# A fused attention and pooling block on 8 cores: the own tokens' pooling sums made among the scale pieces, another order behind the last head, and the shift product on four 32-column tiles

### What does this kernel compute?

```python
# shift, scale, gate = SiLU(cond) @ W_ada + b_ada   (c for latents, c_ctx for context)
hx = rms_norm(x, norm_g) * (1 + scale) + shift
hc = rms_norm(ctx, norm_g) * (1 + scale_c) + shift_c
u, g_pool, q_a, kv_a, g_mla, m_pool, m_mla = split_in(h @ w_in)
# pooling: four channel groups, windows 2/4/8/16 over the tokens
out = ((mean over window of u) - u) @ w_pool * pool_scale
# attention: q from rms_norm(q_a) @ w_qb, keys and values from rms_norm(c_kv) @ w_kvb,
# a rotary key shared by 16 heads; 1024 latent + 256 context keys, one softmax
y_pool = (pool_out * silu(g_pool)) @ w_proj_pool
y_mla  = (attn_out * silu(g_mla)) @ w_proj_mla
y = (sigmoid(m_pool + b) * y_pool + sigmoid(m_mla + b) * y_mla) @ w_out
x = rms_norm(x + gate * y, final_g)
```

### What does the change do?

The stream begins with the first `x` piece, ahead of the scale pieces, with the halo rows `xh` and the window matrix `win` loaded early. The first token's norm, the scaled own rows, their high and low parts, all window sums (24 matmuls of 512 columns in place of 48 of 256) and the turned own rows are made between the scale pieces and kept unscaled in SBUF (`ws`, `hT`); the gain is applied from there, for two groups in the token loop and for the other two ahead of the heads. The first two token tiles are turned there too, with 68 + 24 filler matmuls in place of 32 between the pieces. The last shift piece is used one token tile later; the low part of `qa` moves from GpSimd to VectorE. The product of shift and `wkv` has four 32-column tiles of the array in place of one with two columns. Behind the last head the two sums of the gate move from step 15 to the tail, the order of the pieces `mm`, `pm` and `wo` and of the splits and merges is another, and the split of `pm` 6 moves from GpSimd to VectorE. The diff is cut to what bears on this.

```diff
 STEP_UNITS = [[("gm", 0)], [("mix", 0), ("gp", 0)], [("gp", 1)], [("gm", 1)], [("pp", 0)], [("pp", 1)],
               [("mp", 0)], [("pm", 0), ("pm", 1)], [("gm", 2)], [("mp", 1)], [("gm", 3)], [("pm", 2)], [("pm", 3)],
-              [], [("mm", 0)], [("pm", 4), ("gate", 0), ("pm", 5), ("gate", 1)]]
-TAIL_UNITS = [("mm", 1), ("pm", 6), ("pm", 7), ("wo", 0)]
+              [], [("mm", 0)], [("pm", 4), ("pm", 5)]]
+TAIL_PIECES = [("mm", 2), ("mm", 3), ("pm", 6), ("wo", 0), ("pm", 7), ("wo", 1), ("wo", 2), ("wo", 3)]
 HALVED = ("mm", 0)
-UNIT_PIECES = {"gm": 2, "gp": 2, "mp": 2, "mm": 2, "pp": 2, "pm": 1, "mix": 1, "wo": 4, "gate": 0}
+UNIT_PIECES = {"gm": 2, "gp": 2, "mp": 2, "mm": 2, "pp": 2, "pm": 1, "mix": 1, "wo": 4}
...
 GATE_AFTER = {("gm", 3): 0, ("pm", 2): 1, ("pm", 3): 2, ("mm", 0): 3}
 GATE_STEPS = (11, 12, 13, 14)
 LATE_STEP = 12
...
-                ("x", 2), ("shift", 2), ("x", 3), ("shift", 3), ("x", 4), ("qa", 0), ("u", 0), ("qn", 0),
+FIRST_PIECES = [("x", 0), ("scale", 0), ("scale", 1), ("scale", 2), ("scale", 3), ("x", 1), ("shift", 0), ("x", 2),
+                ("shift", 1), ("x", 3), ("shift", 2), ("x", 4), ("shift", 3), ("qa", 0), ("u", 0), ("qn", 0),
                 ("qn", 1), ("qr", 0), ("u", 1), ("kb", 0), ("u", 2), ("u", 3)]
 def stream_order():
     pieces = list(FIRST_PIECES)
-    for units in STEP_UNITS + [TAIL_UNITS]:
+    for units in STEP_UNITS:
         for kind, n in units:
             pieces += [(kind, n * UNIT_PIECES[kind] + j) for j in range(UNIT_PIECES[kind])]
             if (kind, n) in GATE_AFTER:
                 pieces.append(("gate", GATE_AFTER[kind, n]))
-    return pieces
+    return pieces + TAIL_PIECES
...
+            sp.dma_start(ident[:], k.ident).then_inc(const_in, 16)
             for p in PIECES:
+                if p == ("scale", 0):
+                    sp.dma_start(xh[0:HALO_ROWS, :], k.xh).then_inc(halo_in, 16)
                 if p == ("scale", 2):
-                    sp.dma_start(ident[:], k.ident).then_inc(const_in, 16)
                     sp.dma_start(wkv[:], k.wkv).then_inc(kv_in, 16)
-                if p == ("shift", 3):
-                    sp.dma_start(xh[0:HALO_ROWS, :], k.xh).then_inc(halo_in, 16)
                 if p == ("qr", 0):
                     sp.dma_start(kcs[:], k.kcs).then_inc(tab_in, 16)
                     sp.dma_start(cinv[:], k.cinv).then_inc(tab_in, 16)
...
             nc.gpsimd.memset(ones[:], 1.0).then_inc(ones_rdy, 1)
             pool.wait_ge(ones_rdy, 1)
             nc.gpsimd.memset(xhH[HALO_ROWS:P, :].bitcast(F32), 0.0).then_inc(xh_zero, 1)
+            pool.wait_ge(const_in, 16)
+            pool.dma_start(win[:], k.win).then_inc(win_in, 16)
             pool.wait_ge(xh_zero, 1)
             pool.wait_ge(wgL_rdy, 4)
             for j in range(4):
                 pool.wait_ge(wgH_rdy, 5 + j)
                 nc.gpsimd.tensor_tensor(wc[:, q, 1, :], wg[:, q, :], wc[:, q, 0, :].bitcast(F32), ALU.subtract
                                         ).then_inc(wgL_rdy, 1)
-            pool.wait_ge(xrH_rdy, 1)
-            pool.dma_start(win[:], k.win).then_inc(win_in, 16)
-            nc.gpsimd.tensor_tensor(xrL[:], xr[:], xrH[:].bitcast(F32), ALU.subtract).then_inc(xrL_rdy, 1)
-            low(("qa", 0))
             low(("u", 0))
             low(("u", 1))
...
+                act.wait_ge(win_ps, kt + 1)
+                copy(ws[:, :, kt, :], window_sums(kt)).then_inc(win_act, 1)
+            def gained_window(pair, kt):
+                if pair == 0:
+                    act.wait_ge(win_act, KT // 2)
+                    act.wait_ge(win_dve, KT // 2)
+                else:
+                    act.wait_ge(gtL_rdy, KT)
+                nc.scalar.activation(gtH[pair][:, :, kt, :], ws[:, 2 * pair:2 * pair + 2, kt, :], ACT.Identity,
+                                     scale=gain[:, kt, 0:1]).then_inc(gtH_rdy, 1)
...
+            def weights_high(j):
+                act.wait_ge(wg_rdy, j + 1)
+                q = slice(j * QKT, (j + 1) * QKT)
+                copy(wx[:, q, 0, :], wg[:, q, :]).then_inc(wgH_rdy, 1)
+            square(0)
+            root(0, 1, 1)
+            turned_x(0)
+            square(NKT)
+            root(NKT, 1, 2)
+            act.wait_ge(xr_rdy, 1)
+            copy(xrH[:], xr[:]).then_inc(xrH_rdy, 1)
+            rows = slice(0, HALO_ROWS)
+            act.wait_ge(xh_rdy, 1)
+            copy(xhH[rows, :], xh[rows, :]).then_inc(xhH_rdy, 1)
+            turned_x(1)
+            window_out(0)
             turned_x(2)
+            window_out(2)
+            square(1)
+            root(1, 1, 3)
+            ada_rows(0)
             turned_x(3)
-            square(0)
-            square(1)
-            root(0, 2, 2)
+            window_out(4)
+            ada_rows(1)
+            window_out(6)
+            weights_high(0)
+            weights_high(1)
+            ada_rows(2)
+            weights_high(2)
+            ada_rows(3)
+            weights_high(3)
             for t in range(2, NKT):
                 if t in SHIFT_AT:
                     ada_rows(4 + SHIFT_AT.index(t))
                 turned_x(2 * t + 1)
                 square(t)
                 if t % 2:
-                    root(t - 1, 2, t + 1 + (t > HALO_AT))
-                if t == HALO_AT:
-                    square(NKT)
-                    root(NKT, 1, t + 2)
+                    root(t - 1, 2, t + 2)
+                if t > 2:
+                    gained_window(0, t - 3)
                 for p in HIGH_AFTER.get(t, ()):
                     high(p)
+            gained_window(0, KT - 1)
...
                 dve.wait_ge(ada_ps, m + 1)
                 q = slice(m % 4 * QKT, (m % 4 + 1) * QKT)
                 bias = (V_SC if m < 4 else V_SH) + m % 4 * QKT
-                out = (mod_scale if m < 4 else mod_shift)[:, q, :]
+                out = mod_scale[:, q, :] if m < 4 else shift32[:, q, 0:2]
                 parts = turned_rows(m).rearrange("p (a j) -> p a j", j=2)
...
-                    last.then_inc(win_free if pair else t_free, 1)
+            def window_out(kt):
+                dve.wait_ge(win_ps, kt + 1)
+                nc.vector.tensor_copy(ws[:, :, kt, :], window_sums(kt)).then_inc(win_dve, 1)
+            def gained_window(pair, kt):
+                dve.wait_ge(gtH_rdy, pair * KT + kt + 1)
+                stt(out=gtL[pair][:, :, kt, :], in0=ws[:, 2 * pair:2 * pair + 2, kt, :], scalar=gain[:, kt, 0:1],
+                    in1=gtH[pair][:, :, kt, :].bitcast(F32), op0=ALU.mult, op1=ALU.subtract).then_inc(gtL_rdy, 1)
+            def own_out(n):
+                dve.wait_ge(own_ps, n + 1)
+                nc.vector.tensor_copy(hT[:, 4 * n:4 * n + 4, :], psT[n][:].rearrange("p (a n) -> p a n", n=P)
+                                      ).then_inc(own_free, 1)
             def own_tokens(j):
                 dve.wait_ge(shift_rdy, j + 1)
                 for kt in range(j * QKT, (j + 1) * QKT):
-                    last = ts(hT[:, kt, :], psS[:, kt * P:(kt + 1) * P], gain[:, kt, 0:1], mod_shift[:, kt, 0:1],
-                              ALU.mult, ALU.add)
...
                 rows = P if t0 < NKT else HALO_ROWS
                 settle(nc.vector.reciprocal(rstd[0:rows, t0:t0 + n], rms[0:rows, t0:t0 + n]))
+            def weights(m):
+                modulation(m)
+                gained_weights(m)
+                gained_low(m)
+            dve.wait_ge(rms_rdy, 1)
+            inverse_rms(0, 1)
+            ts(xr[:], x_tile(0), rstd[:, 0:1], None, ALU.mult).then_inc(xr_rdy, 1)
+            turned_x(0)
+            rows = slice(0, HALO_ROWS)
+            dve.wait_ge(rms_rdy, 2)
+            inverse_rms(NKT, 1)
+            ts(xh[rows, :], xh[rows, :], rstd[rows, NKT:NKT + 1], None, ALU.mult).then_inc(xh_rdy, 1)
+            dve.wait_ge(xr_rdy, 1)
+            dve.wait_ge(xrH_rdy, 1)
+            sub_hi(xrL[:], xr[:], xrH[:]).then_inc(xrL_rdy, 1)
+            r = slice(LO_ROWS, HALO_ROWS)
+            dve.wait_ge(xhH_rdy, 1)
+            sub_hi(xhH[r, :], xh[r, :], xhH[r, :]).then_inc(xhL_rdy, 1)
+            turned_x(1)
+            window_out(1)
             turned_x(2)
+            window_out(3)
             turned_x(3)
-            dve.wait_ge(rms_rdy, 1)
-            inverse_rms(0, 2)
+            window_out(5)
+            weights(0)
+            window_out(7)
+            own_out(0)
+            own_out(1)
+            weights(1)
+            dve.wait_ge(rms_rdy, 3)
+            inverse_rms(1, 1)
+            weights(2)
+            weights(3)
             latents_of(0)
-            ts(xr[:], x_tile(0), rstd[:, 0:1], None, ALU.mult).then_inc(xr_rdy, 1)
-            dve.wait_ge(xr_rdy, 1)
-            nc.vector.tensor_copy(xrH[:], xr[:]).then_inc(xrH_rdy, 1)
+            latents_of(1)
+            dve.wait_ge(own_free, 2)
             for t in range(2, NKT):
-                if t > 2:
+                if t > 3:
                     if t % 2 == 0:
-                        dve.wait_ge(rms_rdy, t // 2)
```

(197 more changed lines are left out.)

127 lines of the change are left out of this document (60 added, 67 removed).

### What does the profiler show before the change?

The page is one execution under the profiler, slowest core; times in us unless marked ns, Lnnn a source line. Parts: engine busy times, 40 slices in busy tenths (PEclk is TensorE's granted clock), DMA queues, the critical chain, the costliest instruction groups (busy, mean ns, idle before and its releaser), DMA issues.

```text
span 347.1 us, 5164 instructions; the slowest of 8 cores (336.6 to 347.1 us)
## 1 busy us (share of the span) xinstructions
PE 320.8 (92%) x2028; PEld 277.7 (80%) x2028; DVE 219.1 (63%) x318; ACT 192.9 (56%) x269; POOL 155.5 (45%) x122
## 2 busy tenths in 40 slices
PE   7789999989998999999999999999999799899792
PEld 6667889779968978789888898898888688686582
DVE  0116866748997747755654657556379588866965
ACT  3115657838468847345747656746362753756523
POOL 1001940563907656053255415523551695189800
PEclk9969999999889999889999999999999999999898
DMA  7999499951659288843762672655534969464701
GB/s 172 313 340 342 145 271 357 355 188 46 191 220 329 90 310 266 288 187 125 175 254 87 242 246 101 212 199 190 215 110 150 311 225 276 177 232 166 252 2 60
DMA packets 11768, 73.04 MB, mean 210 GB/s; under 512 B 1568, under 2 KB 1696, under 8 KB 3552
## 3 DMA queue, kind: packets, MB, share of 16 engines
q1 hardware_dynamic: 11600, 72.18, 62.4%
q0 software_dynamic: 144, 0.52, 0.4%
HBM read 72.18 MB, written 0.52 MB: 209 GB/s over the span
## 4 chain that ended last, share of the span: by engine, by line
PE 62%; DVE 19%; DMA 6%; ACT 5%; issue 3%; POOL 2%; SPq 1%; DVEq 0%; ACTq 0%
PE psW L261 8%; PE psW L263 7%; PE psW L262 7%; DMA wraw<-in_stream 6%; PE psT L1353 6%; DVE wlo L586 3%; PE psW L1432 3%; PE psS L1611 2%; PE psS L1612 2%; PE psS L1609 2%; PE psS L1610 2%; PE psS L1608 2%; PE psO L263 2%; PE psO L262 2%; PE psO L261 2%
## 5 line engine op out<-in xcount | busy, mean ns | idle before, releaser
L586 POOL TENSOR_TENSOR wlo<-wraw,whi 128x512 fp32r<-128x512 f32 x96 | 134.7, 1436 | 130.6 <-ACT whi L695 130.6
L695 ACT ACTIVATE whi<-wraw 128x2048 fp32r<-128x2048 f32 x41 | 78.1, 1914 | 10.2 <-DMA wraw<-in_stream 9.2
L586 DVE TENSOR_TENSOR wlo<-wraw,whi 128x2048 fp32r<-128x2048 f32 x17 | 41.2, 2426 | 19.3 <-ACT whi L695 19.3
L954 DVE TENSOR_TENSOR ptL<-psT,ptH 128x512 fp32r<-128x512 f32 (+1 forms) x48 | 27.2, 593 | 21.3 <-ACT ptH L695 21.3
L261 PE MATMUL psW<-whi,hTH 128*128 128x512 f32 (+1 forms) x88 | 35.5, 403 | 4.3 <-POOL wlo L586 2.0
L695 ACT ACTIVATE ptH<-psT 128x512 fp32r<-128x512 f32 (+1 forms) x48 | 23.5, 525 | 22.1 <-PE psT L1353 21.9
L263 PE MATMUL psW<-whi,hTL 128*128 128x512 f32 (+1 forms) x88 | 34.0, 387 | 0.0
L262 PE MATMUL psW<-wlo,hTH 128*128 128x512 f32 (+1 forms) x88 | 34.0, 386 | 0.0
L1184 DVE TENSOR_REDUCE nmax<-psS 128x1 f32<-128x1280 f32 x16 | 23.8, 1488 | 13.5 <-PE psS L1612 13.5
L850 ACT ACTIVATE E<-psS,nmax 128x1280 f32<-128x1280 f32 x16 | 21.3, 1332 | 12.9 <-DVE nmax L1184 12.8
L1353 PE MATMUL psT<-ident,E 128*128 128x128 f32 x160 | 23.0, 275 | 2.2 <-DVE ptL L954 2.2
(11 more groups left out here) (247 smaller groups left out, 782.1 us busy)
## 6 DMA issues: line engine op xcount, KB each, us to landing
wraw<-in_stream SPq DMA_DIRECT2D x58, 1024.0 KB, 6.6
wraw<-in_xk SPq DMA_DIRECT2D x5, 1024.0 KB, 14.0
row<-in_rows SPq DMA_DIRECT2D x6, 256.0 KB, 9.2
wv<-in_wv SPq DMA_DIRECT2D x1, 1024.0 KB, 9.5
wkv<-in_wkv SPq DMA_DIRECT2D x1, 768.0 KB, 12.3
win<-in_win POOLq DMA_DIRECT2D x1, 512.0 KB, 12.7
gate<-in_gate_b SPq DMA_DIRECT2D x1, 512.0 KB, 11.0
xo<-in_xk SPq DMA_DIRECT2D x1, 512.0 KB, 8.3
```

The lines of the kernel that those rows point to most:

```text
L586: last = engine.tensor_tensor(lo(p)[:, cols], raw(p)[:, cols], hi(p)[:, cols].bitcast(F32), ALU.subtract)
L695: return nc.scalar.activation(out, x, ACT.Copy, scale=scale)
L954: return tt(out, x, h.bitcast(F32), ALU.subtract)
```

### What were the times without the change?

| | |
|---|---|
| time, median of 3 runs | 345.86 us (345.57 to 346.57) |
| profiled execution, its own time | 348.92 us |
| its span, slowest core (2) | 347.1 us; cores 336.6 to 347.1 |
| granted TensorE clock, that core | 0.965 of full |
| TensorE busy | 320.8 us (92%), 2028 matmuls |
| VectorE, ScalarE, GpSimd busy | 219.1, 192.9, 155.5 us |
| DMA | 73.04 MB, mean 210 GB/s |
| chain that ended last | PE 62%, DVE 19%, DMA 6%, ACT 5% |

### What happened to the run time?

Change in run time: +2.8%.

The changed kernel takes 356.58 us (median of 4 runs, 356.09 to 367.81) against 346.22 us for the kernel before on the same chip: a ratio of 1.0285, 95% interval 1.0241 to 1.0328. The forecast was 334 us. In some executions (the one of 367.81 us here, one each in the first two experiments, five of six in the last) some cores ran at a lower clock; the comparisons leave these out.

A forecast was written before the change was run, and what follows sets the result against it. It took TensorE as the bound where the change acts (busy 8.00 of 8 us); gains 3 + 1.2 + 2 + 5 + 1 + 1.7 + 1 = 14.9 us, less 3 us given back, left 12 us, so 334 us, range 328.5 to 341.

The forecast's parts named there:

- The stream's gap closes and the latents start 3 us earlier: Ahead of the latents: own row made before the last scale piece lands, closing the 4 us stream gap; some 3 us.
- 48 window matmuls leave the path, with the gain step 5 us: Ahead of the latent norms: 5.8 us of TensorE and 3.23 us of VectorE work go; 5 us counted for overlap.
- The shift product is 2 us shorter: Product of shift and `wkv`: falls from 2.76 us to about a quarter, 2 us less.
- Halo and own-token work leaves the loop, 2.2 us: Token loop: halo's last VectorE step, 1.22 us, and eight own-token transposes, 1 us, leave it.
- The split of `qa` on VectorE and the gained windows give back 3 us: Token loop to query product: the split and added VectorE and ScalarE window work cost 3 us.
- Tail, 2.7 us: Behind the last head: two gate sums move into idle time, 1.7 us; a split goes behind the last merge, 1 us.
- The 1 us for the split: Behind the last head: the 2.85 us split ahead of the last merge goes behind it, 1 us counted.
- The rival that the prediction named: Windows, copies and 0.75 MB delay gained weights 5 us, token loop becomes VectorE-bound; about 351 us; chance of slower 0.07.

The follow-up runs named there:

- the first two experiments: Changed kernel without any filler between the first tokens and the scale pieces: 351.73 us; kernel before with only the new tail: 344.12 us.
- the last: Changed kernel with the gain of groups 2 and 3 applied right behind the query's norm and latents' shift: one comparable execution, 355.22 us, no ratio.

### Why was the prediction wrong?

The main cause of the loss is the work put ahead of the first latent product in TensorE's queue, fillers above all: 68 matmuls without use, there to bridge waits and keep the clock up, where the kernel before had 32 between its pieces. The first latent product starts 11.7 us later (41.6 us against 29.9, median of the cores). That the fillers make half of the loss is shown by taking them out; for the other half the traces show the stages, and no run the single step. On the slowest cores the queue up to there holds 7.9 us more of filler matmuls, 6.4 us of window sums and 1.7 us more of transposes, against 2.2 us less for the scale products and 2.1 us less idle time: together, by unrounded numbers, the 11.6 us between 31.4 and 43.0. With the 24 + 20 fillers between the token tiles taken out the kernel took 352.55 us, with the 24 between the scale pieces taken out as well 351.73 us, against 356.58; with the 44 token fillers taken out of a variant that has the end of the token loop as before, 352.07 against 355.99. So the 44 fillers are 3.9 us of the loss in two pairs, and all 68 are 5.2 us (1.5%, from the ratios to the kernel before of 1.0285 and 1.0134), half of it. The other half is the rest of the new front: without any filler the kernel still takes 1.0134 of the time before, and the new tail is in that. The tail by itself gives 0.9915; if it gives the same here, the front costs 1.0134 / 0.9915 = 1.022, or 7.6 us, with no filler in it.

The traces of these two runs, changed kernel without fillers and kernel before with the new tail, show in which stages that lies. Taken core by core, and then as medians, the first latent product starts 4.9 us later (33.1 us against 28.2), the token loop up to the no-rope query product takes 3.3 us more (the latents in it 29.1 us against 24.2 on the slowest cores, the first of them at half clock), the stage up to the first scores 3.0 us less, and the heads 3.9 us more. Ahead of the latents stand 8.4 us of window sums, part of them at half clock, and behind them a wait of 2.2 us, which goes back to the copies of the last window sum and of the own rows on VectorE. In the heads the step from the first to the second takes 20.3 us against 17.1. No run takes out one of these steps alone, so their share in the end is not shown; and where the window sums were moved behind the second tile's latents, without fillers, the latents started at 28.9 us and the kernel still took 1.0293 of the time before. An early start of the latents is therefore not enough by itself.

Step by step, as the prediction had it:

- *The stream's gap closes and the latents start 3 us earlier.* This is the step that failed. It looked at when data land and took TensorE's time ahead of the latents as free. The gap moved to 28 to 32 us (14 GB/s), since the first slot is released only when the second token tile is squared and turned (28.7 and 29.4 us), behind fillers and window sums. The last piece that the latents need landed at 28.2 us, 2.6 us later than before (25.7), which the step did not count either. The window sums' inputs are ready at 17.2 us, the end of the last halo step on VectorE; the first window sum starts at 24.4 us, behind 88 filler records. The change's description named more fillers than before, and the trace of the kernel before had the price of a filler (ten took 2.5 us); they were left out of the sum.
- *48 window matmuls leave the path, with the gain step 5 us.* They were moved, not taken out: 24 matmuls of twice the width take 6.4 us ahead of the latents in place of an estimated 5.8 us (48 of 0.12 us) behind them. The stage from the no-rope query product to the first scores is 2.5 us shorter, and 2.7 us are lost in the heads: in the first one TensorE waits 3.0 us for the gain of groups 2 and 3. With this gain applied earlier the wait went, the first scores came 2.9 us later, and the one execution that can be compared took 355.2 us. A gain step takes 0.47 us on VectorE alone, and up to 1.5 us while GpSimd splits weights; eight took 6.2 us here and 7.4 us at the earlier place. In the kernel before, where they read the sums from PSUM, eight took 3.2 us. The Trainium skill, page "SBUF — State Buffer", section "Who interferes with whom", says that a VectorE instruction with two inputs in SBUF contends with a GpSimd one that reads SBUF, and that one with a single SBUF input in an ordinary mode does not. The traces agree: 0.47 us each with the sums in PSUM, also where GpSimd was splitting (two of them at 111.9 to 112.8 us), and 1.5 us at worst with them in SBUF.
- *The shift product is 2 us shorter.* The size was right: 2.76 us before, 0.86 us on four 32-column tiles at full clock (1.44 us at half clock for the most part on the changed kernel's slowest core). It bought nothing that shows: in the variants with the shift pieces put back it ran at full clock, and the query product behind it waited 3.8 or 4.8 us for splits on other engines.
- *Halo and own-token work leaves the loop, 2.2 us.* It left, and the stage from the first latent product to the no-rope query product is 49.2 us as it was 49.4. In it two tiles' latents now come before the third tile is turned, so that nothing fills TensorE's wait of 1.1 us for that tile's copies (until 50.3 us); TensorE waits 1.7 us for the last shift, and then runs at half clock for 4 us.
- *The split of `qa` on VectorE and the gained windows give back 3 us.* No such cost shows: with shift pieces and split put back as before the time was 355.99 us, no different, and the token loop is as long as before with the gain steps of groups 0 and 1 in it.
- *Tail, 2.7 us.* The size was right: the tail alone on the kernel before took 344.12 us, ratio 0.9915, 2.9 us; the stage behind the last scores is 52.3 us before and 49.5 us after. The gate sums now stand ahead of the output product, where TensorE had waited 1.9 us. The 1 us for the split is not shown: the split of `pm` 6, 2.29 us, now stands on VectorE ahead of the merge, and TensorE's wait for the last attention output grew from 0.3 to 1.8 us.

The rival that the prediction named, a delay of the gained weights by 5 us through window sums, their copies and transfers, had the right place, but left out the fillers and so had too little of it; the token loop that it feared bound by VectorE kept its length. In the variant without fillers and with the window sums moved behind the second tile's latents, the last scale piece was in use at 26.9 us, so transfers did not forbid a start of the latents at 28.9 us.

Why removing 18 us of fillers from the queue gave only 5: without any filler TensorE waited 2.7 us for the halo rows and 2.2 us for a row copy in place of them, and the granted clock was 0.50 from 12 to 20 us and about 0.5 again from 32 to 40 us, where the first latents run. The Trainium skill, page "TensorE: Matmul & The Clock Gate", section "Part 1: The HAM clock gate", has the clock follow how busy the engine has been; the traces agree in kind: without fillers the clock was 0.50 behind waits of 2.9, 1.2 and 2.7 us and 1.00 again from 24 to 28 us, behind 8 us of work without a wait. By that the fillers of the changed kernel are not pure waste, but, as far as the trace tells, too many: of the 12.2 us in which they run, 7.1 (2.5 of the first 7.6 and all of the second 4.6) lie after the window sums' inputs are ready.

Left open: which part of the 7.6 us that remain without fillers belongs to the window sums and their copies, to the order of the first two tiles, to the clock, and to the gain steps on VectorE; and whether fewer fillers, ending when the window inputs are ready, would keep the clock without the delay. None of this was tried.

### What carries over to other kernels?

Work moved "into a wait" has to be checked against the queue of the engine that does it: add up start to start all that stands ahead of the first product that matters, fillers too, and compare with when the inputs are ready. Here 13.7 us net were added (7.9 + 6.4 + 1.7 - 2.2, by unrounded numbers) and only 2.1 us of idle time took them in. Fillers that still stand in the queue when the data are there delay the next useful product by what they take, here 7.1 us ahead of the first window sum. When sums are parked in SBUF for a later step, the step's price can change with what GpSimd does at the time, here from 0.47 to 1.5 us. And an earlier start of one stage is worth only what the stages behind it can take up.

### What did the runs show of the hardware?

- A long wait of TensorE was paid for twice, by the wait and by the clock behind it. With the shift pieces put back to their old places it waited 4.8 us and then had a granted clock of 0.50 for the next 4 us; the query product took 0.21 us a matmul in the variant with the whole loop end put back, where 0.12 us is its pitch at full clock. On the slowest cores that variant started this product 2.8 us earlier than the changed kernel (81.9 us against 84.7) and ended it 0.7 us earlier.
- VectorE steps of one and two SBUF operands were stretched beside GpSimd's splits: 0.34 us to 0.79 and 1.30 us for a 128x128 tensor_scalar, 0.47 us to 1.5 us for a 128x256 scalar_tensor_tensor. Of the 16 steps of the latter kind on the changed kernel's slowest core, all with no split beside them took 0.47 to 0.48 us, and the four at 1.4 to 1.5 us all ran beside one. For the first, the Trainium skill, page "SBUF — State Buffer", section "Who interferes with whom", says that tensor_scalar can run in a mode that takes the shared ports; the two stretched steps agree with that, without showing the mode.
- Starting the latents 12.7 us earlier, without fillers and with the window sums behind the second tile's latents, moved the end by nothing clear of noise (ratios 1.0293 and 1.0285). Between this start and the no-rope query product the slowest core had a clock of 0.54 from 28 to 36 us (2.2 us more for the latents), 6.8 us of window sums and 1.1 us of own rows, and 1.9 us more of waits than the changed kernel.
